# Routed expert results scaled on the way out of PSUM and added into a residual held in DRAM

### What does this kernel compute?

```python
h = h + merged @ w_out[i]
m = rmsnorm(h, g_moe[i]).reshape(B * S, D)
ids, wts = hierarchical_route(m, ...)      # 1 of 8 groups, then 2 of its 8 experts; two weights per token
# dispatch: every token goes to its two experts of 64
#   y_e = (silu(x @ w_gate[e]) * (x @ w_up[e])) @ w_down[e]      (1024 -> 256 -> 1024)
#   sum over the two experts of  weight * y_e
h = h + moe_dispatch(m, ids, wts, w_gate, w_up, w_down)
n3 = rmsnorm(h, g_ple[i])
h = h + jax.nn.sigmoid(n3 @ w_ple_gate[i]) * (p[i] @ w_ple_proj[i])
out = rmsnorm(h, g_final)
```

### Which lines change?

The results of an expert are multiplied by the tokens' weights in the ScalarE copy out of PSUM (`shares`, a table of weights made by one-hot products on TensorE like `toks`). The residual is written to DRAM (`h_rows`) before the experts, and each scatter adds its rows to it there (`compute_op=ALU.add`), by the same column of token numbers that the gather used, kept in eight small tiles instead of two. A scatter waits until the one before it has landed, since two experts may add to one row. GpSimd's order is now the scatter of expert e-4, then the gather of expert e. At the end SyncE reads `h_rows` alone; `tabs`, `y_rows`, `pp_rows` and the VectorE additions are gone, and `pp` stays in SBUF. One weight load waits for a later semaphore value (`tab_mm` 3).

```diff
-        y2 = at("y2", 104, [P, NT, D])
...
@@ -223,10 +221,9 @@
         ri = small("ri", [P, 2, NT])
...
         toks = small("toks", [CAP, NE + NX], I32)
...
-        idx_y = [small(f"idx_y{i}", [CAP, 1], I32) for i in range(2)]
...
-            sp.wait_ge(tab_mm, 2)
+            sp.wait_ge(tab_mm, 3)
             load_down(2, 2)
             sp.wait_ge(pp_mm, 2 * NT)
             load_down(3, 3)
...
             sp.wait_ge(moe_done, 1)
             for t in range(NT):
-                sp.dma_start(y1[:, t], y_dram[P * t:P * (t + 1), :]).then_inc(y_in[t], 16)
-                sp.dma_start(y2[:, t], y_dram[S + P * t:S + P * (t + 1), :]).then_inc(y_in[t], 16)
+                sp.dma_start(h[:, t], h_dram[P * t:P * (t + 1), :]).then_inc(y_in[t], 16)
                 if t == 0:
 
                     sp.dma_start(gplb[:], g_ple[0:1, :].to_broadcast([P, D])).then_inc(gplb_in, 16)
-            sp.wait_ge(pp_out, 16 * NT)
-            sp.wait_ge(y_mm, NE)
-            for t in range(NT):
-                sp.dma_start(pp[:, t], pp_dram[P * t:P * (t + 1), :]).then_inc(p_in, 16)
 
             sp.dma_start(gfin[:], g_final.rearrange("(a d) -> a d", a=1).to_broadcast([P, D])).then_inc(consts_in, 16)
...
-            pool.iota(aid_less[:], pattern=[[S, 2], [P, NT]], base=-EMPTY, channel_multiplier=1,
+            pool.iota(aid_less[:], pattern=[[0, 2], [P, NT]], base=-EMPTY, channel_multiplier=1,
                       allow_small_or_imprecise_dtypes=True).then_inc(aid_ok, 1)
...
-            def gather(e, u, i):
-
-                b, n = u % 2, i * 2 + u // 2
-                past(pool, xg_in[b], 16 * n)
-                pool.tensor_copy(idx_x[b][:], toks[:, bass.ds(e, 1)]).then_inc(ix_ok, 1)
+            def gather(e, v, n):
+
+                past(pool, xg_in[v % 2], 16 * n)
+                pool.tensor_copy(idx_x[v][:], toks[:, bass.ds(e, 1)]).then_inc(ix_ok, 1)
                 pool.wait_ge(ix_ok, e + 1)
 
                 past(pool, xt_mm, e - 1)
 
                 pool.sem_inc(dma_go, 1)
-                pool.indirect_dma_start(out=xg[b][0:CAP, :], out_offset=None, in_=m_dram[:, :],
-                                        in_offset=bass.IndirectOffsetOnAxis(ap=idx_x[b][:], axis=0),
-                                        bounds_check=last_row, oob_is_err=False).then_inc(xg_in[b], 16)
-
-            def scatter(e, u, i):
-
-                b, n = u % 2, i * 2 + u // 2
-                past(pool, y_out[b], 16 * n)
-                pool.tensor_copy(idx_y[b][:], tabs[:, bass.ds(e, 1)]).then_inc(iy_ok, 1)
-                pool.wait_ge(iy_ok, e + 1)
+                pool.indirect_dma_start(out=xg[v % 2][0:CAP, :], out_offset=None, in_=m_dram[:, :],
+                                        in_offset=bass.IndirectOffsetOnAxis(ap=idx_x[v][:], axis=0),
+                                        bounds_check=last_row, oob_is_err=False).then_inc(xg_in[v % 2], 16)
+
+            def scatter(e, v, n):
+
+                past(pool, y_out[(v + 1) % 2], 16 * n if v % 2 == 0 else 16 * n + 16)
                 pool.wait_ge(y_sb, e + 1)
 
                 pool.sem_inc(dma_go, 1)
-                pool.indirect_dma_start(out=y_dram[:, :],
-                                        out_offset=bass.IndirectOffsetOnAxis(ap=idx_y[b][:], axis=0),
-                                        in_=ysb[b][0:CAP, :], in_offset=None,
-                                        bounds_check=last_result, oob_is_err=False).then_inc(y_out[b], 16)
-
-
-            last_row, last_result = pool.to_reg(S - 1), pool.to_reg(2 * S - 1)
+                pool.indirect_dma_start(out=h_dram[:, :],
+                                        out_offset=bass.IndirectOffsetOnAxis(ap=idx_x[v][:], axis=0),
+                                        in_=ysb[v % 2][0:CAP, :], in_offset=None, compute_op=ALU.add,
+                                        bounds_check=last_row, oob_is_err=False).then_inc(y_out[v % 2], 16)
+
+
+            last_row = pool.to_reg(S - 1)
             for u in range(NBUF):
-                gather(u, u, 0)
-            with pool.Fori(1, NE // NBUF) as i:
-                for u in range(NBUF):
-                    gather(i * NBUF + u, u, i)
-                    scatter((i - 1) * NBUF + u, u, i - 1)
-            last = NE // NBUF - 1
+                gather(u, u, u // 2)
+            pool.wait_ge(h_out, 16 * NT)
+            for u in range(NBUF, 2 * NBUF):
+                scatter(u - NBUF, u - NBUF, (u - NBUF) // 2)
+                gather(u, u, u // 2)
+            with pool.Fori(1, NE // (2 * NBUF)) as i:
+                for v in range(2 * NBUF):
+                    scatter(i * 2 * NBUF + v - NBUF, (v + NBUF) % (2 * NBUF), i * NBUF + v // 2 - NBUF // 2)
+                    gather(i * 2 * NBUF + v, v, i * NBUF + v // 2)
+            scatter(NE - 4, NBUF, NE // 2 - 2)
             pool.wait_ge(toks_ok, 2)
-            gather(NE, 0, last + 1)
-            for u in range(NBUF):
-                scatter(last * NBUF + u, u, last)
-            scatter(NE, 0, last + 1)
+            gather(NE, 0, NE // 2)
+            for v in range(1, NBUF):
+                scatter(NE - 4 + v, NBUF + v, NE // 2 - 2 + v // 2)
+            scatter(NE, 0, NE // 2)
             pool.wait_ge(y_out[0], 16 * (NE // 2 + EX))
             pool.wait_ge(y_out[1], 16 * NE // 2)
...
@@ -883,6 +871,9 @@
             act.wait_ge(h_root, 2 * NT)
             for t in range(NT):
                 act.dma_start(m_dram[P * t:P * (t + 1), :], hn[:, t]).then_inc(hn_out, 16)
+            act.wait_ge(h_ok, NT)
+            for t in range(NT):
+                act.dma_start(h_dram[P * t:P * (t + 1), :], h[:, t]).then_inc(h_out, 16)
...
             for g in range(8):
                 pp_copy(g)
-            act.wait_ge(pp_sb, 2 * NT)
-            for t in range(NT):
-                act.dma_start(pp_dram[P * t:P * (t + 1), :], pp[:, t]).then_inc(pp_out, 16)
-
             def rows_top(e, b):
...
 
                 past(act, y_out[b], uses)
                 for half in range(2):
-                    ins = act.activation(ysb[b][0:CAP, 512 * half:512 * (half + 1)], bank[6 + half][0:CAP, :], ACT.Copy)
+                    ins = act.activation(ysb[b][0:CAP, 512 * half:512 * (half + 1)], bank[6 + half][0:CAP, :], ACT.Copy,
+                                         scale=shares[:, bass.ds(e, 1)])
                 ins.then_inc(y_sb, 1)
...
                 if n == 1:
-                    act.wait_ge(pp_out, 16 * NT)
+                    act.wait_ge(h_out, 16 * NT)
+                    act.wait_ge(shares_ok, 1)
...
             def third_root(t):
-                act.wait_ge(h2_ok, t + 1)
+                act.wait_ge(y_in[t], 16)
                 row_root(h[:, t], trash3[:], 2 * NT + t, t, h2_root)
...
@@ -1367,6 +1356,10 @@
 
                 dve.tensor_tensor(number[k][:], s4[:].rearrange(flat),
                                   aid_less[:, k].unsqueeze(2).to_broadcast([P, NT, NE]), ALU.mult).then_inc(at_ok, 1)
+            dve.wait_ge(hn_out, 16 * NT)
+            for k, s4 in enumerate((sel1, sel2)):
+                dve.tensor_tensor(weight[k][:], s4[:].rearrange(flat),
+                                  wts[:, k].unsqueeze(2).to_broadcast([P, NT, NE]), ALU.mult)
             dve.wait_ge(rank_mm, 1)
             for k, s4 in enumerate((sel1, sel2)):
                 link(dve.tensor_tensor(rt_e[:].rearrange(flat), s4[:].rearrange(flat),
...
             dve.wait_ge(tab_mm, 1)
-            link(dve.tensor_scalar(tabs[:, 0:NE], bank[3][0:CAP, 0:NE], float(EMPTY), None, ALU.add))
-            dve.tensor_scalar(toks[:, 0:NE], tabs[:, 0:NE], TOKEN_BITS, None, ALU.bitwise_and).then_inc(toks_ok, 1)
+            dve.tensor_scalar(toks[:, 0:NE], bank[3][0:CAP, 0:NE], float(EMPTY), None, ALU.add).then_inc(toks_ok, 1)
...
             for k in range(2):
-                link(dve.tensor_tensor(number_x[k][:], edge_x[:].unsqueeze(1).to_broadcast([P, NT, NX]),
+                link(dve.tensor_tensor(weight_x[k][:], edge_x[:].unsqueeze(1).to_broadcast([P, NT, NX]),
                                        slot_x[:, k].unsqueeze(2).to_broadcast([P, NT, NX]), ALU.is_equal))
-                link(dve.tensor_tensor(number_x[k][:], number_x[k][:].bitcast(F32),
+                link(dve.tensor_tensor(number_x[k][:], weight_x[k][:],
                                        aid_less[:, k].unsqueeze(2).to_broadcast([P, NT, NX]), ALU.mult))
+                dve.tensor_tensor(weight_x[k][:], weight_x[k][:],
+                                  wts[:, k].unsqueeze(2).to_broadcast([P, NT, NX]), ALU.mult)
                 dve.tensor_tensor(at_pos[k][:], iota_r[:].unsqueeze(1).to_broadcast([P, NT, CAP]),
                                   part[:, k].unsqueeze(2).to_broadcast([P, NT, CAP]), ALU.is_equal).then_inc(at_ok, 1)
...
                 if n == 0:
-                    dve.wait_ge(tab_mm, 2)
-                    link(dve.tensor_scalar(tabs[:, NE:NE + NX], bank[5][0:CAP, 0:NX], float(EMPTY), None, ALU.add))
```

(58 more changed lines are left out.)

### What does the profiler show before the change?

How to read it: one execution, slowest core, us unless ns; L and a number is a source line. 1 busy time by engine, 2 the same in 40 slices (tenths; PEclk the granted TensorE clock), 3 DMA queues, 4 the chain that set the end, 5 groups by cost and what they waited for, 6 DMA issues and landing times.

```text
span 1323.6 us, 15788 instructions
## 1 busy us (share of the span) xinstructions
PE 1230.4 (93%) x5704; PEld 939.5 (71%) x5704; DVE 838.5 (63%) x956; ACT 751.5 (57%) x890; POOL 469.2 (35%) x317
## 2 busy tenths in 40 slices
PE   2999899999999999998679999999999999999386
PEld 1777455788888888887357777777777777777265
DVE  4463224323333252434669999999999999999564
ACT  4232234521233232223448999999999999999434
POOL 2011000000000040100027778877877778775000
PEclk9999779999999999999879999999999999999689
DMA  9000201122223324362459999999999999998411
GB/s 346 20 1 0 96 0 33 64 96 96 96 96 96 96 69 154 112 247 80 174 205 374 386 378 386 378 383 384 390 391 388 381 385 378 391 385 345 162 80 48
DMA packets 91175, 283.52 MB, mean 214 GB/s; under 512 B 17408, under 2 KB 51200, under 8 KB 65408
## 3 DMA queue, kind: packets, MB, share of 16 engines
q1 hardware_dynamic: 71536, 263.73, 52.0%
q10 hardware_dynamic: 9200, 10.83, 2.4%
q0 software_dynamic: 10400, 8.42, 2.2%
HBM read 285.29 MB, written 23.33 MB: 233 GB/s over the span
## 4 chain that ended last, share of the span: by engine, by line
PE 88%; DVE 6%; ACT 3%; issue 1%; ACTq 1%; DMA 1%; POOL 0%; SPq 0%; POOLq 0%; DVEq 0%
PE bank L1543 18%; PE bank L1545 17%; PE bank L1544 17%; PE bank L1858 9%; PE bank L1862 9%; PE bank L1849 5%; PE bank L1870 4%; PE bank L1649 2%; PE bank L1648 2%; PE bank L1668 1%; PE bank L1537 1%; PE bank L1760 1%; PE bank L1660 1%; DMA y<-y_rows 1%; PE bank L1652 1%
## 5 line engine op out<-in xcount | busy, mean ns | idle before, releaser
L1315 DVE TENSOR_TENSOR gu_lo<-gu,gu_hi 128x2048 fp32r<-128x2048 f32 x130 | 292.2, 2288 | 36.3 <-ACT gu_hi L895 36.1
L895 ACT ACTIVATE gu_hi<-gu 128x2048 fp32r<-128x2048 f32 x130 | 241.8, 1910 | 0.0
L1177 DVE TENSOR_TENSOR unit_lo<-unit_raw,unit_hi 128x2048 fp32r<-128x2048 f32 (+1 forms) x36 | 80.3, 2231 | 152.9 <-ACT unit_hi L792 152.8
L588 POOL DMA_INDIRECT xg<-m_rows,idx_x x65 | 132.8, 2043 | 72.3 <-PE bank L1849 68.9
L1321 DVE TENSOR_TENSOR dn_lo<-dn,dn_hi 128x2048 fp32r<-128x2048 f32 x65 | 148.3, 2282 | 1.1 <-ACT dn_hi L930 1.1
L1858 PE MATMUL bank<-gu_hi,xs 128*128 128x512 f32 x520 | 137.1, 406 | 5.8 <-issue 4.6
L792 ACT ACTIVATE unit_hi<-unit_raw 128x2048 fp32r<-128x2048 f32 (+1 forms) x36 | 65.5, 1821 | 127.7 <-PE bank L1545 118.0
L1862 PE MATMUL bank<-gu_lo,xs 128*128 128x512 f32 x520 | 128.4, 389 | 0.0
L596 POOL COPY idx_y<-tabs 64x1 int32 (+1 forms) x65 | 124.3, 1913 | 0.0
L930 ACT ACTIVATE dn_hi<-dn 128x2048 fp32r<-128x2048 f32 x65 | 124.1, 1910 | 0.0
L582 POOL COPY idx_x<-toks 64x1 int32 (+1 forms) x65 | 106.2, 1634 | 25.2 <-DVE toks L1387 25.2
(11 more groups left out here) (326 smaller groups left out, 2355.8 us busy)
## 6 DMA issues: line engine op xcount, KB each, us to landing
gu<-in_w_e_gate_dram SPq DMA_DIRECT2D x65, 1024.0 KB, 8.7
gu<-in_w_e_up_dram SPq DMA_DIRECT2D x65, 1024.0 KB, 11.3
dn<-in_w_e_down_dram SPq DMA_DIRECT2D x65, 1024.0 KB, 6.8
unit_raw<-in_w_in_dram SPq DMA_DIRECT2D x20, 1024.0 KB, 4.9
unit_raw<-in_w_gproj_dram SPq DMA_DIRECT2D x8, 768.0 KB, 4.5
unit_raw<-in_w_mla_o_dram SPq DMA_DIRECT2D x4, 1024.0 KB, 4.5
unit_raw<-in_w_out_dram SPq DMA_DIRECT2D x4, 1024.0 KB, 4.8
wpg<-in_w_ple_gate_dram SPq DMA_DIRECT2D x4, 1024.0 KB, 11.0
```

Source lines behind the costliest of these rows:

```text
L588: pool.indirect_dma_start(out=xg[b][0:CAP, :], out_offset=None, in_=m_dram[:, :], in_offset=bass.IndirectOffsetOnAxis(ap=idx_x[b][:], axis=0),
L895: act.activation(gu_hi[b][:, :, c].rearrange("p r k n -> p r (k n)"), gu[u][:, :, c].rearrange("p r k n -> p r (k n)"), ACT.Copy).then_inc ...
L1315: dve.tensor_tensor(*(m[:, :, c].rearrange("p r k n -> p r (k n)") for m in (gu_lo[u], gu[u])), gu_hi[u % 2][:, :, c].rearrange("p r k n - ...
```

### What were the times without the change?

| | |
|---|---|
| median of 3 executions | 1325.03 us (1321.28 to 1325.22) |
| profiled execution, its own time | 1325.33 us |
| span of the profiled execution | 1323.6 us |
| TensorE (PE) busy | 1230.4 us, 93% |
| VectorE (DVE) busy | 838.5 us, 63% |
| ScalarE (ACT) busy | 751.5 us, 57% |
| GpSimd (POOL) busy | 469.2 us, 35% |
| HBM read and written | 285.29 MB, 23.33 MB |
| chain that ended last | PE 88%, DVE 6%, ACT 3%, DMA 1% |

### Faster or slower?

New time over old: 1.0192, so slower.

| | before | after |
|---|---|---|
| median | 1324.78 us (4 runs) | 1349.60 us (1346.35 to 1352.32, 4 runs) |
| ratio after / before | | 1.0192, 95% interval 1.0161 to 1.0224 |
| profiled execution, its own time | 1325.33 us | 1351.40 us |
| span of the profiled execution | 1323.6 us | 1349.6 us |
| TensorE (PE) busy in the span | 1230.4 us | 1236.8 us |

The change made the kernel slower by 1.9%. This row answers to the earlier trace rows: the same stretch of the experts after the change, with the same columns (window, length, PE, PEld, DVE, ACT, POOL, clock, DMA, GB/s).

What follows compares the result with a forecast made beforehand. It took TensorE as the limit while experts run, DMA engines at 0.99 and VectorE at 94% beside it. Savings of 5 to 6 and about 4 us, against costs of 1 to 2 and 1 to 3, gave 7 us less: 1318 us, between 1309 and 1345.

Steps and rivals of the forecast that it cites:

- The step of one expert should stay as it is: In the expert loop: no change in step length, on condition that the DMA side bears the adding scatter.
- The strongest rival: Expert loop: adding raises landing to 9.5 us, 60-odd steps follow, 1 us each, about 1380 us; slower overall had 0.33.
- The smaller form: Expert loop: extra reads on DMA engines 0.99 busy stretch each step 0.1 us or so, cancelling the gain; no own chance.
- 5 to 6 us saved: Behind the last expert: tile 0 needs one load, no additions before its root; normed tile starts near 1250, 5 to 6 us saved.
- 4 us from the additions: VectorE chain behind the first normed tile: four additions of 1.3 us leave it, worth about 4 us.
- 1 to 2 us for the last scatter: After the last expert: a cost of 1 to 2 us, since the last scatter now also reads and adds.
- 1 to 3 at the start: Kernel start: 1 to 3 us cost from two VectorE routing products, the extra TensorE table and later-loaded down weights.
- The sum, 7 us less: Whole kernel: the two savings at the end minus the costs at last scatter and start, given as 7 us less.

### Why was the prediction wrong?

I predicted 1318 us, between 1309 and 1345, with a chance of 0.33 for slower; measured were 1349.6 us, 1.9% slower.

**The main cause.** While the experts run, GpSimd now scatters the result of expert e-4 and only then copies the index column and issues the gather of expert e. The adding scatter takes 1.42 us of GpSimd instead of 0.92. That half microsecond moves the index copy into a subtraction of VectorE with two operands in SBUF, and the copy takes 2.46 us in the mean instead of 0.24 with the add left out. The gather leaves 2.4 us later, its rows come too late, and TensorE stood for them 26.5 us in 28 waits. The 63 expert steps, from the second expert to the last, took 536.7 us before the change and 568.2 after it. With the gather issued first again they took 547.1; with the gather left behind the scatter and only the copy moved ahead of it, 548.8. Of the 31.6 us that the steps had lost, some 20 are this. Neither half does it alone: the new order in the kernel before measured 1325.3 us, ratio 1.0005 (0.9995 to 1.0015), its copies taking 0.32 us in the mean, and with the add left out and the new order kept, the steps took 536.5 us.

**The second cause.** The other 10.5 us stay when the first cause is taken away, and there the DMA engines are the limit. With the gather first one of the three loads of each expert, the up weights, landed 18.5 us after its issue, against 10.3 with the add left out, and ScalarE waited 28.4 us for it; the queue of gathers and scatters took 7.0% of the engines instead of 5.0% for nearly the same bytes. A separate residual for odd and even experts, which takes away the wait for the scatter before, left the steps at 547.3 us. In the changed kernel itself this limit does not show: the same load landed after 11.3 us, and nothing waited for it. That these 10.5 us are the added work of the DMA engines is in part argued: the other parts of the change were tried and cost the steps nothing, but no run left out the add alone with the gather first.

Point by point:

- *"The step of one expert should stay as it is, if the DMA side bears the adding scatter."* This is the step that failed, twice. The larger part, some 20 us, came another way than through the DMA side, one which I had not looked for: I judged the ScalarE and GpSimd work by whether it was on the chain before, and did not follow what the new order on GpSimd put in front of the gather. The smaller part is the condition: the DMA side could not have borne the adding scatter at the old pace, as the 10.5 us show that stayed with the gather first. The forecast had quoted 0.99 busy DMA engines before the change and still set the likeliest price of more work for them at zero.
- *The strongest rival, that each scatter waits for the landing of the one before and the steps follow it at 1380 us:* the landing went from 6.5 to 7.3 us, not to 9.5, and with that wait taken away the kernel was no faster in either order (1352.7 us against 1349.6, and 1330.4 against 1326.0 with the gather first). The wait is there, but it costs the steps nothing.
- *The smaller form, that the extra reads stretch each step by 0.1 us or so:* this is the second cause, and it is larger: 10.5 us over 63 steps are 0.17 us a step.
- *5 to 6 us saved between the last scatter's landing and the first normed tile:* right, and a little more. 14.4 us before (1241.3 to 1255.7), 7.9 after (1278.2 to 1286.05), 6.5 saved.
- *4 us from the additions that leave the work behind it:* right. From the first normed tile to the end it took 67.9 us before and 63.6 after.
- *1 to 2 us for the last scatter, 1 to 3 at the start:* 2.8 and 2.4 us; the first was set too low. The last scatter's instruction alone took 3.38 us, beside two subtractions of VectorE. Of the 2.4 us, 1.6 are the step of the first expert (9.2 before, 10.8 after), where TensorE makes the table of weights; the step behind it took 8.5 us instead of 9.6, so part of this was only moved from there.
- *The sum, 7 us less:* the middles of its four terms give 6. Without the add it comes out near that: 1316.6 us were measured, ratio 0.9927 (0.9905 to 0.9950). The gain at the end is real; the add inside the DMA, behind which the index copy now stands, is what turned it.

The Trainium skill bears on both causes. "SBUF — State Buffer", section "SBUF: two separate sides", says that VectorE and GpSimd share a pair of ports as an exclusive lock, which a VectorE operation with two SBUF inputs holds for its whole length against a GpSimd operation that reads SBUF. It adds that the side that starts first gets them. This case's trace agrees: where the scatter ahead of the copy ended at 861.25 us, 0.22 us after a subtraction had started, the copy ended as the first subtraction did, at 863.35; where the scatter ended 0.28 us ahead of the subtraction, the copy took 0.20 us. "Collectives: The Full Stack", section "The bandwidth ceiling: the fold count and why AG ≠ RS ≠ AR", says of the add in a ReduceScatter between cores, which the DMA engines do, that it costs through its two source reads rather than the arithmetic. That is another use of such an add; the share of the engines that rose from 5.0% to 7.0% at nearly the same bytes fits it, and no run here tells the read from the arithmetic.

A few single steps of the changed kernel grew by about 3 us at once (11.2, 11.7 and 11.5 us instead of 8.52), though TensorE stood only 1.3 to 1.6 us for its rows in them. The rest is the clock: behind the first of these waits the granted clock stood at 0.50 (1.2 GHz) from 794 to 797 us, after 1.00 (2.4 GHz) ahead of it. With the gather first no step from the second expert on was longer than 10.4 us. Open is why other waits as long, one of 1.9 us among them, were not followed by a lower clock.

### What carries over to other kernels?

On an engine that works through its program in order, ask what each reordered pair now waits for, even where the engine is a third idle. A request for the next input is at risk behind the result of an earlier one, and most of all with a small copy between them that another engine can hold up. The order alone cost nothing here, so a control with each half of the change by itself is what finds such a pair. Work handed to DMA engines that are already 0.99 busy is not free; here some 2% more of their time stands beside a stretch that was 2% longer. A saving at the end of a kernel (10.9 us here) is paid once, a change inside a loop 63 times.

### What was not expected of the hardware?

- The GpSimd instruction that issues an indirect scatter of 64 rows took 0.92 us plain and 1.42 us with the add.
- A 64x1 int32 copy on GpSimd took 0.20 us when the scatter ahead of it ended 0.28 us before a 128x2048 float32 subtraction of VectorE started, and was recorded with 2.56 us (2.10 from the end of the scatter) when the scatter ended 0.22 us after. The half microsecond of the add decided which.
- The ScalarE copy out of PSUM with a scale per partition took 677 ns for 64x512, without it 586 ns.
